# Rounding numbers of the phase tables of a state-space block: from VectorE to ScalarE

## What was changed

A column `magic` of 12582912 is filled once by GpSimd. R is made by a ScalarE activation (Identity, scale by the phase, bias from that column) in place of a VectorE multiply and add. The subtraction that follows stays on VectorE.

```diff
         hpi, hpiB = smt(1)
+        magic, magicB = smt(1)
+        S.op("pool", lambda e: e.memset(magic, MAGIC), 0.3, (), (magicB,), prio=0)
         S.op("pool", lambda e: e.memset(hpi, math.pi / 2.0), 0.3, (), (hpiB,), prio=0)
...
                     act(P3[:, gg, :], iota_t[:, 0:257], AF.Copy, scale=og, n=257, reads=(iotaB, om8B), parts=(tabPB,),
                         prio=8)
-                    ts(R3[:, gg, :], iota_t[:, 0:257], og, MAGIC, ALU.mult, ALU.add, n=257, rate=1.28,
-                       reads=(iotaB, om8B), parts=(tabRB,), prio=8)
+                    act(R3[:, gg, :], iota_t[:, 0:257], AF.Identity, scale=og, bias=magic, n=257,
+                        reads=(iotaB, om8B, magicB), parts=(tabRB,), prio=8)
                 stt(tabP, tabR, MAGIC, tabP, ALU.subtract, ALU.subtract, n=514, reads=(tabPB, tabRB), writes=(tabPB,),
                     prio=8)
```

## The program it belongs to

```python
def _s5_scan(u, lam_re, lam_im, log_step, b_re, b_im, c_re, c_im, d_skip):
    ...
    lam_bar = jnp.exp(lam * step)                                  # (G=64, P=64), complex
    b_bar = ((lam_bar - 1.0) / lam)[..., None] * b_mat
    bu = jnp.einsum("gph,blgh->blgp", b_bar, u32.astype(jnp.complex64))
    a = jnp.broadcast_to(lam_bar, bu.shape)
    _, states = lax.associative_scan(combine, (a, bu), axis=1)     # forward in time
    y = jnp.real(jnp.einsum("ghp,blgp->blgh", c_mat, states))
    ...

def reference(...):
    xn = _rmsnorm(h, norm_g)
    proj = jnp.einsum("bld,de->ble", xn, w_in)     # (2064, 2048) x (2048, 9216) per core
    v_c, g_c, z_c, u_s, z_s, gl_c, gl_s = _split_columns(proj)
    y_c = _conformer_conv(v_c, g_c, z_c, dw_w, dw_b, ln_g, ln_b)
    y_s = _s5_scan(u_s, ...)
    y_s = gelu(y_s); y_s = y_s * sigmoid(y_s @ w_glu + b_glu); y_s = y_s * silu(z_s)
    merged = gate_c * (y_c @ w_conv) + gate_s * (y_s @ w_ssm)
    return _rmsnorm(h + merged @ w_out, final_g)
```

## Where the time went without the edit

| | |
|---|---|
| time, median of 3 runs | 1574.27 us (1574.03 to 1577.21) |
| profiled execution | 1574.02 us, span 1572.4 us on the slowest core |
| spans of the 8 cores | 1565.2 to 1572.4 us |
| PE busy | 1527.1 us (97%) |
| VectorE (DVE) busy | 988.6 us (63%) |
| ScalarE (ACT) busy | 620.4 us (39%) |
| chain of waits, by engine | PE 86%, DVE 5%, DMA 4%, issue 2%, ACT 2% |

### Profiler output for the unedited kernel

How to read it: one execution, slowest core, us unless ns; L and a number is a source line. 1 busy time by engine, 2 the same in 40 slices (tenths; PEclk the granted TensorE clock), 3 DMA queues, 4 the chain that set the end, 5 groups by cost and what they waited for, 6 DMA issues and landing times.

```text
span 1572.4 us, 26095 instructions; the slowest of 8 cores (1565.2 to 1572.4 us)
## 1 busy us (share of the span) xinstructions
PE 1527.1 (97%) x9056; PEld 880.1 (56%) x9056; DVE 988.6 (63%) x1688; ACT 620.4 (39%) x1095; POOL 105.0 (7%) x207
## 2 busy tenths in 40 slices
PE   6999999999998999999999999999999999999997
PEld 5888788888874444444444444444444444444443
DVE  2787888989882536997544444464444444767765
ACT  4565365555653485566322222222222222122222
POOL 1000000000100000000010100100010010000000
PEclk9999999999999999999999999999999999999998
DMA  9975797788687866775575875855766564727663
GB/s 229 211 149 88 134 131 143 139 150 146 108 138 174 201 124 137 139 198 161 106 120 98 126 125 100 131 99 99 117 101 101 94 108 81 234 95 238 211 217 123
DMA packets 137729, 221.07 MB, mean 141 GB/s; under 512 B 21952, under 2 KB 84672, under 8 KB 136896
## 3 DMA queue, kind: packets, MB, share of 16 engines
q0 software_dynamic: 30272, 96.48, 40.7%
q1 hardware_dynamic: 106752, 121.35, 27.8%
q10 hardware_dynamic: 576, 1.58, 0.3%
HBM read 269.10 MB, written 53.02 MB: 205 GB/s over the span
## 4 chain that ended last, share of the span: by engine, by line
PE 86%; DVE 5%; DMA 4%; issue 2%; ACT 2%; SPq 0%; DVEq 0%; POOL 0%; ACTq 0%; POOLq 0%
PE ps L451 44%; PE ps L1157 31%; PE ps L1593 10%; DVE CY L425 2%; DMA WS<-w_main 2%; DMA c_scr<-ST 1%; DVE XM L436 1%; DVE ST L425 1%; DMA CY<-x_t 1%; ACT ST L418 1%; ACT CY L418 0%; ACT L418 0%; DVE CY L1009 0%; PE ps L748 0%; PE ps L457 0%
## 5 line engine op out<-in xcount | busy, mean ns | idle before, releaser
L451 PE MATMUL ps<-XM,WS 128*128 128x258 bf16 (+1 forms) x3328 | 415.5, 282 | 9.8 <-ACT ST L418 3.7
L451 PEld LDWEIGHTS ps<-XM,WS 128*128 128x128 bf16 x3328 | 324.4, 98 | 80.1 <-issue 13.3
L1157 PE MATMUL ps<-XM,WS 128*128 128x512 bf16 x1312 | 302.8, 379 | 1.4 <-DMA WS<-w_main 1.0
L451 PE MATMUL ps<-CY,WS 128*128 128x512 bf16 x1280 | 292.6, 379 | 0.8 <-DMA WS<-g_scr 0.8
L425 DVE TENSOR_TENSOR ST<-ps,ST 128x512 f32<-128x512 f32 x144 | 99.2, 690 | 215.4 <-PE ps L1157 114.6
L1157 PEld LDWEIGHTS ps<-XM,WS 128*128 128x128 bf16 x1312 | 128.2, 98 | 156.8 <-issue 2.6
L451 PEld LDWEIGHTS ps<-CY,WS 128*128 128x128 bf16 x1280 | 125.2, 98 | 152.1 <-issue 1.3
L1157 PE MATMUL ps<-ST,WS 128*128 128x512 bf16 x768 | 181.4, 379 | 0.0
L418 ACT ACTIVATE ST<-ST,SM 128x512 f32<-128x512 f32 (+1 forms) x129 | 96.2, 749 | 210.1 <-DVE ST L425 209.9
L436 DVE SCALAR_TENSOR_TENSOR ST<-ps,ST 128x512 f32<-128x512 f32 x132 | 91.3, 691 | 129.5 <-PE ps L451 128.9
L441 ACT COPY ST<-ps 128x512 f32<-128x512 f32 x132 | 77.1, 586 | 241.1 <-PE ps L1157 236.8
(11 more groups left out here) (121 smaller groups left out, 1378.3 us busy)
## 6 DMA issues: line engine op xcount, KB each, us to landing
WS<-w_main POOLq DMA_DIRECT2D x112, 512.0 KB, 6.9
WS<-w_br POOLq DMA_DIRECT2D x32, 512.0 KB, 6.4
CY<-x_t SPq DMA_DIRECT2D x30, 516.0 KB, 20.3
CY<-x SPq DMA_DIRECT2D x28, 512.0 KB, 7.7
out<-CY SPq DMA_DIRECT2D x26, 512.0 KB, 3.5
WS<-w_dw POOLq DMA_DIRECT2D x32, 320.0 KB, 10.2
z_scr<-ST SPq DMA_DIRECT2D x64, 128.0 KB, 5.0
ST<-z_scr SPq DMA_DIRECT2D x32, 256.0 KB, 4.4
```

The source lines that it names most:

```text
L451: return lambda e: e.matmul(a[0], a[1], a[2], start=a[3], stop=a[4])
L1157: return lambda e: e.matmul(ps[bk], wv[:, k, :], rhs(k), start=first and k == 0, stop=k == 7, skip_group_check=True)
```

## Timing with the edit

The edit hardly moved the run time (-0.30%).

The changed kernel takes 1570.38 us (median of 6 runs, 1567.68 to 1572.74); the kernel before, in the same comparison, 1574.15 us. The ratio is 0.9970 with a 95% interval of 0.9959 to 0.9981, so it is 0.2 to 0.4% faster. The profiled execution has a span of 1569.0 us on its slowest core.

A forecast was written before the change was run, and what follows sets the result against it. The prediction took PE to bound the state-space stage; minus 2.8 us transpose waits, minus 2 us idle and plus 1 us ScalarE waits gave near minus 3.8 us, so 1570.5 us, from 1563 to 1577 us 8 times in 10.

The forecast's parts named there:

- VectorE 22 us lighter frees PE: State-space stage: 64 VectorE instructions, 22.1 us, go; relief of VectorE can win at most 12 us of PE waits there.
- ScalarE bursts ahead of PSUM evacuations: Rival, fixed engine order: longer ScalarE bursts stall PE, some 5 us more, 1579 us; slower by over 0.2% had chance 0.20.
- The 2.8 us of waits for transposes will go.: State-space stage: PE's 2.8 us of waits for transposes that need a VectorE tile disappear, minus 2.8 us.
- Some 2 us of the idle time from 460 to 500 us.: Between 460 and 500 us: some of PE's near 5 us of idle time goes, minus 2 us.
- After the stage an earlier end is worth little.: Behind the stage: PE is full again with independent projections, so an earlier VectorE end gains little more; no size given.
- About 1 us more waiting for ScalarE.: State-space stage: PE waits about 1 us more for ScalarE, since PSUM is also emptied there, plus 1 us.
- 32 us more ScalarE time, 499 ns each.: State-space stage: 64 added ScalarE instructions at 499 ns, about 32 us; ScalarE goes from 23 to about 27 of 40 us.

## Looking back

### Why the prediction was right, and where its reasons were wrong

The forecast of 1570.5 us, 3.8 us faster, met the time: 1570.38 us, ratio 0.9970 (0.9959 to 0.9981). That it met was luck: its reason, VectorE's relief, was mostly wrong, and the gain had another cause.

**The main cause.** The kernel is faster because moving one operation made the scheduler write another fixed order for all engines, and this order leaves PE waiting less. In the state-space stage of core 4 (from the last matmul of the norm sums to the first 512-wide one of the projections behind the stage) PE idled 10.7 us before, 7.5 us with the change and 8.1 us with the new order alone. With the changed kernel's order but the rounding numbers still on VectorE, the kernel ran at 0.9966 of before (0.9956 to 0.9976), the whole of the gain. With the move but the old order it ran at 1.0028 (1.0012 to 1.0044). And with all work as before and only the modelled duration of this operation raised from 0.35 to 0.37 us, it ran at 0.9974 (0.9964 to 0.9983), with 7.6 us of PE idle in the stage.

**"VectorE 22 us lighter frees PE" (forecast: most of 3.8 us).** VectorE did get lighter, 988.6 to 970.2 us. In the new order that took the stage from 393.9 us (operation on VectorE) to 392.8 us (on ScalarE), 1.1 us in the medians over cores of one execution each, too little to show in the measured times. In the old order the same move made the kernel 0.28% slower, some 4.4 us. The step that failed was to price the relief as if the order of the work stayed, and to keep the reordering only as a risk: it was the main effect, and its sign was not to be read from the rows. The loss that the forecast feared from ScalarE bursts ahead of PSUM evacuations, some 5 us, is close to what the move costs in the old order.

**"The 2.8 us of waits for transposes will go."** They did not: 4.1 us on the changed kernel's slowest core; on core 4, 4.1 us before and 2.9 us after (140 to 527 us).

**"Some 2 us of the idle time from 460 to 500 us."** The slowest core of before had PE idle for 5.07 us there, but the seven others only 2.1 to 2.4 us (40 us less PE's busy time). After, it is 1.8 us on every core. The chain of waits of that core ran through a store of 20.84 us at 466 us, and its longest wait for a ScalarE evacuation was 3.9 us; on each of the seven others no store stands in the chain of the stage and the longest such wait was 1.6 us. Its stage took 400.5 us, where six of the others had 395.4 to 396.0. I had taken what one core met in one execution for a property of the kernel. A stage that decides a forecast has to be read on more than one core.

**"After the stage an earlier end is worth little."** True as far as it goes, but the projections became 1.9 us shorter through the order alone: 824.5 us before, 822.6 changed, 822.3 with the order alone. PE's waits on core 4 from 527 to 1370 us, before and after, show a part of it (L1157 and L1159 are the matmuls of these projections, L441 copies out of PSUM):

```profile
PE ps L1157 <- ACT ST L441: 2.5, 3, 0.9
PE ps L1157 <- DVE ST L425: 1.0, 1, 1.0
PE ps L1157 <- DVE WS L425: 0.9, 1, 0.9
PE ps L451 <- DMA WS<-g_scr: 0.4, 1, 0.4
```

```profile
PE ps L1159 <- ACT ST L441: 2.0, 2, 1.1
PE ps L1159 <- DVE WS L425: 1.6, 2, 0.9
```

The sum is 4.8 us before and 3.6 us after; a wait for a VectorE result in ST and one for a load are gone. That is 1.2 of the 1.9 us.

**"About 1 us more waiting for ScalarE."** With the operation moved and the old order kept it was 4.7 us more on core 4: the waits for the activations that empty PSUM went from 4.6 to 7.8 us, and 1.5 us for copies came new. In the changed kernel these waits instead fell, 4.6 to 3.7 us on core 4, because the order placed the evacuations anew.

**"32 us more ScalarE time, 499 ns each."** The size was off for one instruction and near for the sum. On core 4 of the kernel with the move alone, where the two kinds have lines of their own, the multiply (L418) has a median of 496 ns and the new instruction (L994) one of 587 ns:

```profile
L418 ACT ACTIVATE CY<-SM x64: 493/496/511, 145.1 to 474.6; 128x257 f32<-128x257 f32 x64
L994 ACT ACTIVATE CY<-SM x64: 584/587/601, 145.5 to 475.0; 128x257 f32<-128x257 f32 x64
```

Over the whole kernel ScalarE's busy time rose by 28.8 us, less than 64 times 587 ns (37.6 us), since neighbours overlap: where two activations of this kind follow each other on core 4, the second starts some 96 ns before the first ends (median). The Trainium skill (ScalarE: Activation LUTs, What ACT_TABLE_LOAD costs) puts each per-partition pointer operand at about 93 ns, and the overlap of instructions back to back at about the same. Both agree with the trace: 587 - 496 = 91 ns for the bias column (the function differs too, Copy against Identity), and the 96 ns of overlap.

**What stays open.** Which exchange in the order saves which wait was not isolated; the windows only show that with the new order alone PE of core 4 idles 1.3 us less between 380 and 420 us, where its whole stage is 1.6 us shorter. Whether less work on VectorE would help if ScalarE did not take it over was not run, nor another place for the moved operation in ScalarE's queue.

### What to carry to other kernels

Where a program writes its own order from modelled durations, a change to one operation is two changes. Time it also with the order kept and with the order alone (compute the order with one variant and emit the other), and time one meaningless change of a duration: here 20 ns in the model moved the kernel by 0.26%, beside 0.30% for the change, so a difference of this size says nothing here of the engine that does the work.

### What was not expected of the hardware

- PE's time followed the order of the queues far more than VectorE's load. With the same work on the same engines (only the modelled duration of one operation was set to 0.37 or 0.05 us in place of 0.35, and ScalarE's table loads came out as 25 and 24 in place of 28) the kernel ran at 0.9974 and at 1.0177 of before, a spread of about 2%, while VectorE's busy time was 988.6 us before and 987.1 us in the slow one.
- For a given order the parts of the span often repeat closely: the changed kernel's stage was 392.7 to 392.9 us on seven of eight cores. Not always: the stage of the kernel with the new order and the operation on VectorE took 393.7 to 394.0 us on eleven cores of its two profiled executions and 398.2 to 406.9 us on the other five. Differences of 1 us between kernels can be read on cores that agree, while the time of the slowest core scatters over 5 us (1567.68 to 1572.74).
- A ScalarE instruction with a scale column and a bias column (Identity) took 587 ns where one with only the scale column (Copy) took 496 ns, on the same row of 257 elements.
